# Expert rows of a token summed on TensorE by diagonal matrices instead of on VectorE, in a two-layer mixture-of-experts kernel

## The chip, the cores and the metric

The kernel runs on one core of one Trainium2 chip. The metric is device time in microseconds, lower is better. The core's engines are called PE (TensorE), DVE (VectorE), ACT (ScalarE), POOL (GpSimd) and SP (SyncE, which only issues transfers here).

## The reference, cut to what matters

Two layers run over 512 tokens of 1,024 float32 values. Each ends with a mixture of experts: a router picks 6 of 64 experts per token, each picked expert turns the token's row into an output row, and the token receives the sum of its six rows with six weights, plus the row of a shared expert. The result is gated by `g2` and added to the stream `h`. After the last layer `h` is normalised and written out.

```python
wts = wts / jnp.sum(wts, axis=-1, keepdims=True) * ROUTED_SCALE
...
routed = jax.ops.segment_sum(yb.reshape(P, D), row_tok, num_segments=T + 1)[:T]
shared = (jax.nn.silu(h @ sw_gate) * (h @ sw_up)) @ sw_down
return (routed + shared).astype(h.dtype)
...
h = h + g2 * moe_ffn(...)
...
return rmsnorm(h, final_norm_w)
```

## The kernel before

The 512 tokens are four tiles (`TT = 4`) of 128 tokens, one token per partition. In each layer `experts(l)` runs on every engine. It routes, puts the shared expert's rows in `acc`, and then goes through some 65 blocks of 128 routed rows. POOL gathers the rows of a block, PE multiplies, ACT and DVE split operands in a high and a low part, and POOL scatters the finished rows to the DRAM tensor `rows_of_experts`, six rows to a token. All of these loops are written out in order on each engine, and semaphores hold them together.

When the last block has been scattered, the part that is changed begins. It is called the combine below, and there is one at the end of each layer.

- SP (L467 to L474) loads `yl`, the six rows of each token of a tile, into one of two buffers, as two transfers of three rows each (rows 0 to 2, then rows 3 to 5). The loads of tiles 0 and 1 are issued at once. Those of tiles 2 and 3 wait until the sums of the tile two before are done.
- DVE (L1552 to L1560) adds the rows to `acc`, one after the other, each with the token's weight (L1557), and each instruction waits for the one before. After tile t it runs `variance(t - 1)` (L1543, L1544): two instructions on one column, and in the last layer also the final normalisation of that tile (L1548).
- POOL (L620 to L625) multiplies `acc` by `g2b` and adds it to `h`, for tiles 0 to 2. For tile 3 DVE does both (L1563, L1564).
- ACT (L1177, L1179) squares and sums each finished tile of `h`, and takes the square root that DVE's `variance` asks for.
- PE has nothing to do in the combine.

After layer 0's combine SP loads the weights of layer 1's short convolution (L396), POOL loads rows of constants (L520, L525), and DVE scales `h` (L1570) for PE's transposes (L958). After layer 1's combine SP stores the tiles (L481) and the kernel ends.

Of the kernel before, what the change touches and what calls it, by code (L numbers as in the profile page):

```python
# [6 lines left out]
P = 128  # L7
# [4 lines left out]
KC = D // P  # L12
TT, TC = N // P, NCTX // P
# [6 lines left out]
EXPERTS, TOPK, GROUPS, TOPG = 64, 6, 8, 4  # L20
# [11 lines left out]
HB = 512  # L32
DEPTH = 2
UNIT = KC // 2 * 2 * DE
# [5 lines left out]
def build(nc, a, out, scratch):  # L40
# [7 lines left out]
    with stack:  # L48
# [5 lines left out]
        def region():  # L54

            return ExitStack()
# [146 lines left out]
        rf = region()  # L203
        fTh = rf.enter_context(nc.sbuf_tensor("fTh", [P, KC, N], f32r))
        rf.close()
        raw45 = mm("raw45", [P, 2, UNIT])
        rf = region()
        rw = rf.enter_context(nc.sbuf_tensor("rw", [P, KC, EXPERTS], f32))
# [53 lines left out]

        PER = {"f_done": TT, "f_stored": 16 * TT, "fT_ps": KC, "fT_out": KC, "lg_ps": 1, "sc_out": 1, "st_ps": 1, "f_var": TT, "f_std": TT, "rt": 1,
               "rk_in": 1, "rk_ps": 1, "places": 1, "hot": 2 * TT * TOPK, "hot_used": TT * TOPK, "tables": 4, "be_ps": 1, "rconst_in": 32,
               "rw_hi": 1, "rw_lo": 1, "fT_hi": KC, "comb": TT * TOPK, "hfin": TT - 1, "hlast": 1, "n_var": TT, "n_std": TT, "gated": TT - 1,
               **{f"yl_in{b}{part}": 16 * TT // 2 for b in range(2) for part in range(2)}}
        L = {name: [sem(name)] * DEPTH for name in PER}
        at = lambda l, name, n: PER[name] * l + n
# [78 lines left out]
        def _(sp):  # L347
# [50 lines left out]
            def experts(l):  # L398
# [69 lines left out]
                sp.sem_inc(s["fence"], 1)  # L468
                for t in range(TT):
                    if t >= 2:  # L470
                        sp.wait_ge(s["comb"], at(l, "comb", TOPK * (t - 1)))
                    for part in range(2):
                        k3 = slice(part * TOPK // 2, (part + 1) * TOPK // 2)
                        sp.dma_start(yl[:, t % 2, k3, :], Y3[l][:, t, k3, :]).then_inc(s[f"yl_in{t % 2}{part}"], 16)  # L474
# [11 lines left out]
        def _(pool):  # L486
# [35 lines left out]
            def load_ffn_rows(l):  # L522
                load_row(l, SH2, b2b, ab_in)
                load_row(l, SC2, a2b, ab_in)
                pool.dma_start(nrow[:, :], a["norm_ffn_w"][l:l + 1, :].partition_broadcast(P).rearrange("p a d -> p (a d)")).then_inc(ab_in, 16)  # L525
# [40 lines left out]
            def experts(l):  # L566
                s = {k: v[l] for k, v in L.items()}
                pool.wait_ge(h_new, 2 * TT * (l + 1))
                if l + 1 < DEPTH:
                    load_row(l + 1, G1, g1b, g1_in)  # L570
                def settled(name, value):

                    pool.wait_ge(s[name], value)
                    pool.sem_inc(s["fence"], 1)


                pool.wait_ge(kr_copy, 2)
                cn = Counts(pool, l)
                for u in range(3):
                    settled("whd" if u == 2 else "whg", 2 * cn.shared_split(u))  # L580
                    nc.gpsimd.tensor_tensor(wl[:, u, :], raw(u), wh[:, u, :].bitcast(f32), ALU.subtract).then_inc(s["w_d" if u == 2 else "w_gu"], 1)
                pool.wait_ge(s["tables"], at(l, "tables", 4))
                pool.wait_ge(s["f_stored"], at(l, "f_stored", 16 * TT))
                last = pool.value_load(last_loop_pair[0:1, 2 * l:2 * l + 1], min_val=10, max_val=MAXP - 2) + 1

                def gather(b, i, behind):
                    if behind:
                        settled("x_used", cn.n(b, i - 1) + 1)
                    nc.gpsimd.tensor_copy(xid[:, b:b + 1], ttab[:, bass.ds(2 * i + b, 1)]).then_inc(s["x_id"], 1)  # L589
                    settled("x_id", cn.n(b, i) + 1)  # L590


                    nc.gpsimd.indirect_dma_start(  # L593
                        xg[:, b, :], None, F_dram[l][:, :], bass.IndirectOffsetOnAxis(ap=xid[:, b:b + 1], axis=0),
                        bounds_check=N - 1, oob_is_err=False).then_inc(s[f"x_in{b}"], 16)

                def scatter(b, i, behind):
                    if behind:
                        settled(f"yw{b}", 16 * (i + cn.off))
                    nc.gpsimd.tensor_copy(yid[:, b:b + 1], vtab[:, bass.ds(2 * i + b, 1)]).then_inc(s["y_id"], 1)  # L600
                    settled("y_id", cn.n(b, i) + 1)
                    settled("ye0", cn.block(b, i))
                    settled("ye1", cn.block(b, i))
                    nc.gpsimd.indirect_dma_start(  # L604
                        Y_dram[l][:, :], bass.IndirectOffsetOnAxis(ap=yid[:, b:b + 1], axis=0), yo[:, b, :], None,
                        bounds_check=N * 8 - 1, oob_is_err=False).then_inc(s[f"yw{b}"], 16)

                def step(b, i, first=False, last=False, last_pair=False):
                    if not last_pair:
                        gather(b, i + 1, True)  # L610
                    if not first:
                        pb, pi = prior(b, i)
                        scatter(pb, pi, behind=not (type(pi) is int and pi == 0))

                for b in range(2):
                    gather(b, 0, False)
                run_blocks(pool, last, step)
                scatter(1, last, True)

                pool.wait_ge(g2_in, 16 * (l + 1))  # L620
                for t in range(TT - 1):
                    pool.wait_ge(s["comb"], at(l, "comb", TOPK * (t + 1)))
                    nc.gpsimd.tensor_tensor(acc[:, t, :], acc[:, t, :], g2b[:, :], ALU.mult).then_inc(s["gated"], 1)
                    pool.wait_ge(s["gated"], at(l, "gated", t + 1))
                    nc.gpsimd.tensor_tensor(h[:, t, :], h[:, t, :], acc[:, t, :], ALU.add).then_inc(s["hfin"], 1)  # L625

            experts(0)
            load_ffn_rows(1)
            pool.wait_ge(L["hlast"][0], 1)
            load_row(1, G2, g2b, g2_in)  # L630
            experts(1)

# [2 lines left out]
        def _(pe):  # L635
# [202 lines left out]
            def experts(l):  # L838
# [108 lines left out]
                hidden_T(1, cn.block(1, last))  # L947
                down(1, cn.block(1, last), cn.split(1, last, 2))

            experts(0)  # L950

            for k in range(KC):
# [30 lines left out]
        def _(act):  # L983
# [187 lines left out]
            def next_norm(l):  # L1171

                s = {k: v[l] for k, v in L.items()}
                for t in range(TT):
                    name = "hfin" if t + 1 < TT else "hlast"
                    act.wait_ge(s[name], at(l, name, t % (TT - 1) + 1))
                    nc.scalar.activation(acc[:, t, :], h[:, t, :], ACT.Square, accum_out=ssq[:, t:t + 1]).then_inc(sq_done, 1)  # L1177
                    act.wait_ge(s["n_var"], at(l, "n_var", t + 1))
                    nc.scalar.activation(rstd[:, t:t + 1], rstd[:, t:t + 1], ACT.Sqrt).then_inc(s["n_std"], 1)  # L1179
# [38 lines left out]
        def _(dve):  # L1218
# [7 lines left out]
            def link(ins):  # L1226

                mark(ins)
                dve.wait_ge(chain, steps[0])
# [148 lines left out]
            def experts(l):  # L1378
# [158 lines left out]
                    unit(0, 0, u)  # L1537
                run_blocks(dve, last, step)
                hidden_lo(1, cn.block(1, last))
                def variance(t):  # L1540

                    dve.wait_ge(sq_done, 2 * TT + TC + 2 * TT * l + t + 1)
                    link(V.tensor_scalar(rstd[:, t:t + 1], ssq[:, t:t + 1], 1.0 / D, EPS, ALU.mult, ALU.add))  # L1543
                    V.reciprocal(rstd[:, t:t + 1], rstd[:, t:t + 1]).then_inc(s["n_var"], 1)  # L1544
                    if l + 1 == DEPTH:
                        dve.wait_ge(s["n_std"], at(l, "n_std", t + 1))
                        dve.wait_ge(fw_in, 16)
                        V.scalar_tensor_tensor(h[:, t, :], h[:, t, :], rstd[:, t:t + 1], b2b[:, :], ALU.mult, ALU.mult).then_inc(fin_o, 1)  # L1548


                dve.wait_ge(s["ye0"], cn.tile(TT - 1))
                for t in range(TT):  # L1552
                    for k in range(TOPK):
                        if k % (TOPK // 2) == 0:
                            name = f"yl_in{t % 2}{k // (TOPK // 2)}"
                            dve.wait_ge(s[name], at(l, name, 16 * (t // 2 + 1)))
                        V.scalar_tensor_tensor(acc[:, t, :], yl[:, t % 2, k, :], wts[:, t, k:k + 1], acc[:, t, :], ALU.mult, ALU.add).then_inc(s["comb"], 1)  # L1557
                        dve.wait_ge(s["comb"], at(l, "comb", TOPK * t + k + 1))
                    if t:
                        variance(t - 1)  # L1560

                dve.wait_ge(g2_in, 16 * (l + 1))
                link(V.tensor_tensor(acc[:, TT - 1, :], acc[:, TT - 1, :], g2b[:, :], ALU.mult))  # L1563
                V.tensor_tensor(h[:, TT - 1, :], h[:, TT - 1, :], acc[:, TT - 1, :], ALU.add).then_inc(s["hlast"], 1)  # L1564
                variance(TT - 1)

            experts(0)
# [73 lines left out]
```

## Time and profile before

| | us |
|---|---|
| median of 3 runs | 2197.64 |
| lowest and highest run | 2195.64, 2199.49 |
| the profiled execution | 2198.09 |
| its span, first to last instruction | 2196.3 |
| layer 0's combine, first load of `yl` issued to `variance(3)` done | 1159.9 to 1214.8 |
| layer 1's combine, first load of `yl` issued to last normalisation done | 2133.1 to 2193.2 |

The profile is of one execution. A busy time is the time an engine spent in instructions. A wait is put down to the instruction that released it. PE's clock is shown as the share of full speed that was granted: 1.0 is 2.4 GHz and 0.5 is 1.2 GHz.

### The profile page before, as it was taken

The numbers are of one execution on the slowest core, as the hardware profiler recorded it, in microseconds if no ns is written. First come the engines' busy times: TensorE is split into PE (matmuls) and PEld (weight loads), VectorE is DVE, ScalarE is ACT, GpSimd is POOL, SyncE is SP. The second block draws the span as 40 slices with busy tenths as digits, with TensorE's granted clock in tenths as the row PEclk, the third lists the DMA queues.
The fourth block names the chain that finished last, engine by engine and source line by source line (L and its number), as shares of the span: only waits on it lengthen the run. The fifth ranks groups of instructions, "written<-read, shape, count | busy, mean of one in ns | idle before, by whom it ended". The sixth has DMA issues, their size and how long they took to land.

```text
span 2196.3 us, 31763 instructions
## 1 busy us (share of the span) xinstructions
PE 1930.8 (88%) x8950; PEld 1478.0 (67%) x8950; DVE 1637.3 (75%) x2170; ACT 1296.7 (59%) x1930; POOL 502.0 (23%) x614
## 2 busy tenths in 40 slices
PE   3988999887999999999990799977999999999960
PEld 1534555366888888888870587466888888888850
DVE  0105896456999999999987443366999999999968
ACT  2203334123888888888871321023888888888851
POOL 3000001021333333333323000021333333333313
PEclk8999999988999999999995799988999999999985
DMA  6424555016999999999988231025999999999955
GB/s 253 139 76 193 192 192 202 33 78 237 362 379 386 390 378 370 375 373 367 379 312 308 87 87 29 7 95 202 366 366 369 387 398 388 384 382 385 367 196 215
DMA packets 186145, 586.55 MB, mean 267 GB/s; under 512 B 41317, under 2 KB 75189, under 8 KB 160880
## 3 DMA queue, kind: packets, MB, share of 16 engines
q1 hardware_dynamic: 145664, 529.52, 64.8%
q0 software_dynamic: 40432, 56.40, 7.1%
q8 instruction: 28, 0.46, 0.1%
q14 instruction: 21, 0.17, 0.0%
HBM read 597.20 MB, written 74.55 MB: 306 GB/s over the span
## 4 chain that ended last, share of the span: by engine, by line
PE 84%; DVE 10%; ACT 2%; DMA 2%; issue 1%; POOL 0%; SPq 0%; DVEq 0%; ACTq 0%; POOLq 0%
PE pp L640 19%; PE pp L642 19%; PE pp L641 19%; PE pp L932 5%; PE pp L817 5%; DVE acc L1557 4%; PE pp L711 3%; PE pp L791 2%; PE pp L652 2%; PE pp L764 1%; PE pp L876 1%; PE pp L695 1%; PE pp L784 1%; PE pp L917 1%; DMA hc<-in_ctx 1%
## 5 line engine op out<-in xcount | busy, mean ns | idle before, releaser
L1389 DVE TENSOR_TENSOR wl<-adaw,wh 128x1024 fp32r<-128x1024 f32 x520 | 613.5, 1220 | 42.0 <-ACT wh L1094 41.4
L1094 ACT ACTIVATE wh<-adaw 128x1024 fp32r<-128x1024 f32 x532 | 541.0, 1086 | 12.9 <-PE pp L642 12.9
L640 PE MATMUL pp<-wh,xTh 128*128 128x512 f32 x1040 | 419.7, 404 | 8.2 <-DVE wl L1389 8.2
L641 PE MATMUL pp<-wl,xTh 128*128 128x512 f32 x1040 | 409.0, 393 | 0.0
L642 PE MATMUL pp<-wh,xTl 128*128 128x512 f32 x1040 | 408.3, 393 | 0.0
L1389 DVE TENSOR_TENSOR wl<-raw,wh 128x1024 fp32r<-128x1024 f32 x260 | 307.1, 1222 | 39.0 <-ACT wh L1094 38.8
L604 POOL DMA_INDIRECT rows_of_experts<-yo,yid x130 | 133.3, 1026 | 718.6 <-ACT yo L1146 707.1
L1094 ACT ACTIVATE wh<-raw 128x1024 fp32r<-128x1024 f32 x260 | 263.7, 1082 | 0.0
L640 PE MATMUL pp<-wh,hTh 128*128 128x512 f32 x552 | 231.9, 420 | 18.9 <-DVE hTl L1402 10.0
L640 PEld LDWEIGHTS pp<-wh,xTh 128*128 128x128 f32 x1040 | 198.4, 191 | 46.4 <-issue 4.3
L642 PEld LDWEIGHTS pp<-wh,xTl 128*128 128x128 f32 x1040 | 197.0, 189 | 42.2
L1138 ACT ACTIVATE xTh<-pp 128x512 fp32r<-128x512 f32 x260 | 141.2, 595 | 139.9 <-PE pp L932 139.9
L641 PEld LDWEIGHTS pp<-wl,xTh 128*128 128x128 f32 x1040 | 197.6, 190 | 36.4
L642 PE MATMUL pp<-wh,hTl 128*128 128x512 f32 x552 | 220.4, 399 | 0.0
L641 PE MATMUL pp<-wl,hTh 128*128 128x512 f32 x552 | 218.2, 395 | 0.0
L593 POOL DMA_INDIRECT xg<-rows_for_experts,xid x130 | 147.9, 1138 | 117.8 <-POOL xid L589 105.8
L1518 DVE TENSOR_TENSOR xTl<-pp,xTh 128x512 fp32r<-128x512 f32 x260 | 166.0, 677 | 2.1 <-ACT xTh L1138 2.1
L932 PEld LDWEIGHTS pp<-ident,xg 128*128 128x128 f32 x1040 | 136.7, 192 | 10.7 <-DMA xg<-rows_for_experts,xid 0.3
L932 PE MATMUL pp<-ident,xg 128*128 128x128 f32 x1040 | 137.2, 275 | 0.0
L640 PEld LDWEIGHTS pp<-wh,hTh 128*128 128x128 f32 x552 | 106.5, 193 | 38.2 <-issue 10.5
L642 PEld LDWEIGHTS pp<-wh,hTl 128*128 128x128 f32 x552 | 105.7, 191 | 24.2
L641 PEld LDWEIGHTS pp<-wl,hTh 128*128 128x128 f32 x552 | 106.6, 193 | 17.8
(285 smaller groups left out, 2675.1 us busy)
## 6 DMA issues: line engine op xcount, KB each, us to landing
adaw<-in_exp_w_gate SPq DMA_DIRECT2D x195, 512.0 KB, 5.4
adaw<-in_exp_w_up SPq DMA_DIRECT2D x195, 512.0 KB, 6.8
adaw<-in_exp_w_down SPq DMA_DIRECT2D x65, 1024.0 KB, 7.4
raw<-in_exp_w_down SPq DMA_DIRECT2D x65, 1024.0 KB, 7.4
adaw<-in_ada_w SPq DMA_DIRECT2D x22, 2048.0 KB, 7.4
raw<-in_exp_w_gate SPq DMA_DIRECT2D x65, 512.0 KB, 4.8
raw<-in_exp_w_up SPq DMA_DIRECT2D x65, 512.0 KB, 6.8
yl<-rows_of_experts SPq DMA_DIRECT2D x16, 1536.0 KB, 9.7
```

Source lines behind the costliest of these rows:

```text
L593: nc.gpsimd.indirect_dma_start(xg[:, b, :], None, F_dram[l][:, :], bass.IndirectOffsetOnAxis(ap=xid[:, b:b + 1], axis=0), bounds_check=N - ...
L604: nc.gpsimd.indirect_dma_start(Y_dram[l][:, :], bass.IndirectOffsetOnAxis(ap=yid[:, b:b + 1], axis=0), yo[:, b, :], None, bounds_check=N * ...
L640: mmul(o, lh, rh, start=start, stop=False)
L641: mmul(o, lh, rl, start=False, stop=False)
L642: return mmul(o, ll, rh, start=False, stop=stop)
L817: ins = mmul(bank(base + n % 2), left(k, t), wv[:, k, half * HB:(half + 1) * HB], start=(k == 0), stop=(k == KC - 1))
L932: ins = nc.tensor.transpose(bank(g)[:, k * P:(k + 1) * P], xg[:, b, kk:D:KC], ident[:, :])
L1094: nc.scalar.activation(wh[:, u, cols], raw(r)[:, cols], ACT.Copy).then_inc(s["whd" if u == 2 else "whg"], 1)
L1138: nc.scalar.activation(xTh[:, b, g * KC // 2:(g + 1) * KC // 2, :].rearrange("p k n -> p (k n)"), bank(g), ACT.Copy).then_inc(s["x_hi"], 1)
L1389: ins = V.tensor_tensor(wl[:, u, cols], raw(r)[:, cols], wh[:, u, cols].bitcast(f32), ALU.subtract)
L1518: V.tensor_tensor(xTl[:, b, part, :].rearrange("p k n -> p (k n)"), bank(g), xTh[:, b, part, :].rearrange("p k n -> p (k n)").bitcast(f32) ...
L1557: V.scalar_tensor_tensor(acc[:, t, :], yl[:, t % 2, k, :], wts[:, t, k:k + 1], acc[:, t, :], ALU.mult, ALU.add).then_inc(s["comb"], 1)
```

## The change

PE takes over four of the six rows of each token. For each tile and each of the rows 0, 1, 3 and 4, DVE first builds a 128 by 128 matrix that has the tokens' weights on its diagonal (`diag`, 16 of them in all, made from `ident`). PE multiplies it with the rows in `yl`, in float32, and accumulates the four products in PSUM (`pp`), in two halves of 512 columns: eight products of 128x512 a tile. DVE still adds rows 2 and 5 with L1557's instruction, then adds the PSUM sum to `acc`, multiplies by `g2b` and adds to `h`, for all four tiles. POOL does nothing for the combine. SP's loads of tiles 2 and 3 wait for DVE's two sums and for PE's products of the tile two before. POOL's loads of constants after layer 0's combine wait for DVE's last row sum there, and its load of `g2b` for the last tile of `h`. `variance(t - 1)` now runs after `h` of tile t is written.

```diff
@@ region
+        gap_d = rf.enter_context(nc.sbuf_tensor("gap_d", [P, UNIT], f32))
+        diag = rf.enter_context(nc.sbuf_tensor("diag", [P, TT * 4, P], f32))
@@ sync, experts
                     if t >= 2:
-                        sp.wait_ge(s["comb"], at(l, "comb", TOPK * (t - 1)))
+                        sp.wait_ge(s["comb"], at(l, "comb", 2 * (t - 1)))
+                        sp.wait_ge(s["cps"], at(l, "cps", t - 1))
@@ gpsimd
-                pool.wait_ge(g2_in, 16 * (l + 1))
-                for t in range(TT - 1):
-                    pool.wait_ge(s["comb"], at(l, "comb", TOPK * (t + 1)))
-                    nc.gpsimd.tensor_tensor(acc[:, t, :], acc[:, t, :], g2b[:, :], ALU.mult).then_inc(s["gated"], 1)
-                    pool.wait_ge(s["gated"], at(l, "gated", t + 1))
-                    nc.gpsimd.tensor_tensor(h[:, t, :], h[:, t, :], acc[:, t, :], ALU.add).then_inc(s["hfin"], 1)
             experts(0)
+            pool.wait_ge(L["comb"][0], 2 * TT)
             load_ffn_rows(1)
-            pool.wait_ge(L["hlast"][0], 1)
+            pool.wait_ge(L["hfin"][0], TT)
             load_row(1, G2, g2b, g2_in)
@@ tensor, experts
+                pe.wait_ge(s["diag"], at(l, "diag", 1))
+                for t in range(TT):
+                    if t >= 2:
+                        pe.wait_ge(s["hfin"], at(l, "hfin", t - 1))
+                    for j, k in enumerate((0, 1, 3, 4)):
+                        if j % 2 == 0:
+                            name = f"yl_in{t % 2}{j // 2}"
+                            pe.wait_ge(s[name], at(l, name, 16 * (t // 2 + 1)))
+                        for half in range(2):
+                            ins = mmul(pp[t % 2][:, half * HB:(half + 1) * HB], diag[:, 4 * t + j, :], yl[:, t % 2, k, half * HB:(half + 1) * HB], start=(j == 0), stop=(j == 3))
+                    ins.then_inc(s["cps"], 1)
@@ vector, experts
                 hidden_lo(1, cn.block(1, last))
+                dve.wait_ge(s["w_d"], cn.split(1, last, 2))
+                for t in range(TT):
+                    for j, k in enumerate((0, 1, 3, 4)):
+                        ins = V.tensor_scalar(diag[:, 4 * t + j, :], ident[:, :], wts[:, t, k:k + 1], None, ALU.mult)
+                ins.then_inc(s["diag"], 1)
...
-                for t in range(TT):
-                    for k in range(TOPK):
-                        if k % (TOPK // 2) == 0:
-                            name = f"yl_in{t % 2}{k // (TOPK // 2)}"
-                            dve.wait_ge(s[name], at(l, name, 16 * (t // 2 + 1)))
+                dve.wait_ge(g2_in, 16 * (l + 1))
+                for t in range(TT):
+                    for part, k in enumerate((2, 5)):
+                        name = f"yl_in{t % 2}{part}"
+                        dve.wait_ge(s[name], at(l, name, 16 * (t // 2 + 1)))
                         V.scalar_tensor_tensor(acc[:, t, :], yl[:, t % 2, k, :], wts[:, t, k:k + 1], acc[:, t, :], ALU.mult, ALU.add).then_inc(s["comb"], 1)
-                        dve.wait_ge(s["comb"], at(l, "comb", TOPK * t + k + 1))
+                        dve.wait_ge(s["comb"], at(l, "comb", 2 * t + part + 1))
+                    dve.wait_ge(s["cps"], at(l, "cps", t + 1))
+                    link(V.tensor_tensor(acc[:, t, :], acc[:, t, :], pp[t % 2][:, :], ALU.add))
+                    link(V.tensor_tensor(acc[:, t, :], acc[:, t, :], g2b[:, :], ALU.mult))
+                    V.tensor_tensor(h[:, t, :], h[:, t, :], acc[:, t, :], ALU.add).then_inc(s["hfin"], 1)
                     if t:
                         variance(t - 1)
-
-                dve.wait_ge(g2_in, 16 * (l + 1))
-                link(V.tensor_tensor(acc[:, TT - 1, :], acc[:, TT - 1, :], g2b[:, :], ALU.mult))
-                V.tensor_tensor(h[:, TT - 1, :], h[:, TT - 1, :], acc[:, TT - 1, :], ALU.add).then_inc(s["hlast"], 1)
                 variance(TT - 1)
```

## Rows read from the trace of the kernel before

**Rows 1.** The page: share of the span, then the chain that ended last.

```profile
PE 1930.8 (88%) x8950; PEld 1478.0 (67%) x8950; DVE 1637.3 (75%) x2170; ACT 1296.7 (59%) x1930; POOL 502.0 (23%) x614
...
PE 84%; DVE 10%; ACT 2%; DMA 2%; issue 1%; POOL 0%; SPq 0%; DVEq 0%; ACTq 0%; POOLq 0%
```

**Rows 2.** Windows over both combines: first wait, then sums, of layer 0, then 1.

```profile
core 0: us, PE busy (x) PEld busy (x) DVE busy (x) ACT busy (x) POOL busy (x), PEclk, DMA share, GB/s
...
1159.90:1166.60 6.70, 0.00 (x0) 0.00 (x0) 0.01 (x1) 0.00 (x0) 0.00 (x0) 0.50 0.86 331
1166.60:1213.20 46.60, 0.00 (x0) 0.00 (x0) 45.61 (x32) 5.34 (x10) 19.28 (x9) 0.50 0.93 324
2133.10:2139.20 6.10, 0.00 (x0) 0.00 (x0) 0.00 (x0) 0.00 (x0) 0.00 (x0) 0.50 0.84 320
2139.20:2193.20 54.00, 0.00 (x0) 0.00 (x0) 50.63 (x38) 6.69 (x13) 17.64 (x6) 0.50 0.56 226
```

**Rows 3.** Chain of waits inside layer 0's combine: start, length, instruction.

```profile
1173.20 1.30 DVE acc L1557
...
1174.52 1.30 DVE acc L1557
...
1175.84 3.25 DVE acc L1557
...
1179.12 3.25 DVE acc L1557
...
1182.40 1.29 DVE acc L1557
```

**Rows 4.** Timeline around them, and layer 0's end: start, length, idle before.

```profile
1174.64 3.36 POOL L623 TENSOR_TENSOR acc<-acc,g2b 128x1024 f32<-128x1024 f32 x1 [16.55 <-DVE acc L1557]
1178.08 3.20 POOL L625 TENSOR_TENSOR h<-h,acc 128x1024 f32<-128x1024 f32 x1
...
1211.98 1.22 DVE L1564 TENSOR_TENSOR h<-h,acc 128x1024 f32<-128x1024 f32 x1
1213.24 1.06 ACT L1177 ACTIVATE acc<-h 128x1024 f32<-128x1024 f32 x1 [2.18 <-DVE h L1564]
...
1214.61 0.16 DVE L1544 RECIPROCAL rstd<-rstd 128x1 f32<-128x1 f32 x1
```

**Rows 5.** Timeline of layer 1's combine: its lead, one normalisation beside POOL, its end.

```profile
2123.66 0.42 DVE L1402 TENSOR_TENSOR hTl<-pp,hTh 128x256 fp32r<-128x256 f32 x1
...
2159.64 2.84 DVE L1548 SCALAR_TENSOR_TENSOR h<-h,rstd,b2b 128x1024 f32<-128x1024 f32 x1 [0.27 <-ACT rstd L1179]
...
2191.29 0.15 DVE L1543 TENSOR_SCALAR rstd<-ssq 128x1 f32<-128x1 f32 x1 [1.22 <-ACT acc L1177]
...
2191.92 1.28 DVE L1548 SCALAR_TENSOR_TENSOR h<-h,rstd,b2b 128x1024 f32<-128x1024 f32 x1 [0.27 <-ACT rstd L1179]
```

**Rows 6.** The loads of `yl` (L474): four together and their landings, then a later pair.

```profile
L474 SPq DMA_DIRECT2D yl<-rows_of_experts x4: 320/387/435, 1159.9 to 1161.6; - x4
...
DMA to landing us min/median/max: 6.6/11.4/15.9
...
1174.51 0.80 SPq L474 DMA_DIRECT2D yl<-rows_of_experts  x2
...
DMA to landing us min/median/max: 8.1/9.8/11.4
```

**Rows 7.** Windows of 2 us while `yl` is loaded, layer 0 twice, layer 1 once.

```profile
1168.00:1170.00 2.00, 0.00 (x0) 0.00 (x0) 1.97 (x2) 0.00 (x0) 0.00 (x0) 0.50 1.03 436
...
1176.00:1178.00 2.00, 0.00 (x0) 0.00 (x0) 2.00 (x1) 0.00 (x0) 2.00 (x1) 0.50 0.83 225
...
2140.00:2142.00 2.00, 0.00 (x0) 0.00 (x0) 1.93 (x3) 0.00 (x0) 0.00 (x0) 0.50 1.01 430
```

**Rows 8.** Float32 products of 128x512: 128 at full clock, then three in a window at half clock.

```profile
L817 PE MATMUL pp<-adaw,oT x128: 592/592/668, 1367.9 to 1422.5; 128*128 128x512 f32 x128
...
L817 PE MATMUL pp<-adaw,catT x3: 1057/1057/1057, 381.2 to 382.9; 128*128 128x512 f32 x3
```

**Rows 9.** PE's busy time and granted clock in windows (us, busy, clock, DMA).

```profile
380.00:381.00 1.00, 0.60 (x1) 0.81 0.00 0
382.00:383.00 1.00, 1.00 (x3) 0.50 0.00 0
384.00:385.00 1.00, 1.00 (x3) 0.98 0.00 0
...
1222.00:1224.00 2.00, 1.47 (x6) 0.50 0.57 166
...
1504.00:1508.00 4.00, 2.02 (x9) 1.00 1.02 396
```

**Rows 10.** DVE's groups by shape: busy, mean ns of one.

```profile
L1518 DVE TENSOR_TENSOR xTl<-pp,xTh 128x512 fp32r<-128x512 f32 x260 | 166.0, 677 | 2.1 <-ACT xTh L1138 2.1
...
L1484 DVE TENSOR_SCALAR hot_s<-place_row,slotf 128x128 f32<-128x128 f32 x48 | 13.4, 280 | 6.5 <-PE pp L917 6.5
...
L1357 DVE TENSOR_TENSOR acc<-acc,b2b 128x1024 f32<-128x1024 f32 x8 | 9.8, 1225 | 0.3
```

**Rows 11.** The short convolution's weights (L396), issued behind layer 0's last loads of `yl`.

```profile
L396 SPq DMA_DIRECT2D w<-in_od_w_in x6: 587/1737/5470, 1187.2 to 1199.8; - x6
...
DMA to landing us min/median/max: 7.2/7.9/12.1
```

More of the change, by code:

```diff
@@ L205, in build @@
         rf.close()
+        rf = region()
+        gap_d = rf.enter_context(nc.sbuf_tensor("gap_d", [P, UNIT], f32))
+        diag = rf.enter_context(nc.sbuf_tensor("diag", [P, TT * 4, P], f32))
+        rf.close()
         raw45 = mm("raw45", [P, 2, UNIT])
@@ L264, in build @@
                "rk_in": 1, "rk_ps": 1, "places": 1, "hot": 2 * TT * TOPK, "hot_used": TT * TOPK, "tables": 4, "be_ps": 1, "rconst_in": 32,
-               "rw_hi": 1, "rw_lo": 1, "fT_hi": KC, "comb": TT * TOPK, "hfin": TT - 1, "hlast": 1, "n_var": TT, "n_std": TT, "gated": TT - 1,
+               "rw_hi": 1, "rw_lo": 1, "fT_hi": KC, "comb": 2 * TT, "hfin": TT, "n_var": TT, "n_std": TT, "diag": 1, "cps": TT,
                **{f"yl_in{b}{part}": 16 * TT // 2 for b in range(2) for part in range(2)}}
@@ L1174, in next_norm @@
                 for t in range(TT):
-                    name = "hfin" if t + 1 < TT else "hlast"
-                    act.wait_ge(s[name], at(l, name, t % (TT - 1) + 1))
+                    act.wait_ge(s["hfin"], at(l, "hfin", t + 1))
                     nc.scalar.activation(acc[:, t, :], h[:, t, :], ACT.Square, accum_out=ssq[:, t:t + 1]).then_inc(sq_done, 1)
```

## The prediction

> **What bounds the kernel now.** I read the page first. PE is busy for 88% of the span and carries 84% of the chain that ended last; DVE carries 10% [rows 1]. That share of DVE is worth reading by place, because the edit touches only the two combines. The windows show them: PE does nothing there, its clock stands at 0.50, and DVE is busy for 45.6 of 46.6 us in layer 0 and 50.6 of 54.0 us in layer 1 [rows 2]. Before each lies a wait for the first load of `yl`, 6.7 and 6.1 us. So both combines are wholly on the path, and DVE ends last in them.
>
> The chain inside the combine shows what DVE's time is made of. A row sum takes 1.30 us, and the next starts 1.32 us later. But two in a row take 3.25 us [rows 3]. The timeline says what runs beside them: POOL's two instructions on the tile before, 1174.6 to 1181.3 [rows 4]. The pattern repeats behind tiles 0, 1 and 2, so there are six long sums in layer 0. In layer 1 the second stretch beside POOL meets a normalisation as well, 2.84 us against 1.28 us for the last one, which has no POOL beside it [rows 5].
>
> **The loads.** A load is 1.5 MB. The four issued together land from 6.6 us after the first issue (1166.5) to 15.9 us after the last (1177.5), so one follows another by (1177.5 - 1166.5) / 3 = 3.7 us [rows 6], at 430 to 436 GB/s [rows 7]. Eight loads need 29.6 us; even without waits the last cannot land before 1166.5 + 7 x 3.7 = 1192.4 in layer 0, and 2139.2 + 25.9 = 2165.1 in layer 1.
>
> **What the change removes.** 16 of 24 row sums per layer, POOL's six instructions, and with these the long instructions on DVE: 6 x (3.25 - 1.30) = 11.7 us in layer 0. That gain needs no faster engine, only an idle POOL.
>
> **What it adds, on DVE.** Sixteen diagonal matrices per layer. The nearest row is a 128x128 instruction with a column operand, 0.28 us [rows 10], so 4.5 us. DVE ends its last work before the wait at 2124.1 and the first load lands at 2139.2 [rows 2, 5], so 2124.1 + 4.5 = 2128.6 is hidden, and would cost 4.5 us if that gap were gone. The wait on `w_d` is for DVE's own earlier instruction: nothing. Per tile, three instructions of 1,024 columns: two from SBUF at 1.24 us a step (1211.98 to 1213.24 with its handoff [rows 4]; 1.225 alone [rows 10]) and one that reads PSUM. No row has a PSUM read of that width. Two reads of 512 at 0.68 us would be 1.35 us, the SBUF form 1.22 us [rows 10]; I take 1.29. A tile's DVE work is 2 x 1.32 + 1.29 + 2 x 1.25 = 6.4 us.
>
> **What it adds, on PE.** Four products per load. At full clock 128 such products start over 54.6 us, 0.43 us each; at half clock three start 0.85 us apart [rows 8]. So a load costs PE 1.7 or 3.4 us, always below the 3.7 us by which loads follow one another, and PE adds only a tail behind the last load. Which clock? After a pause products start slowly and the clock is back at 0.98 some 3 to 4 us later; gappy work shows both 0.50 (busy 1.47 of 2 us) and 1.00 (2.02 of 4 us) [rows 9]. PE would be busy over 90% of the time while slow and under half while fast. I take the middle, 2.6 us, and keep both ends.
>
> The Trainium skill (FP8 and Floating Point Precision, TensorE Precision Notes) speaks against this change: "True FP32: 4 passes through PE array". If four passes meant four times 512 columns, a product would take 0.85 us at full clock, not the 0.43 us of the row. What that would do is the last rival below.
>
> **SP and POOL queues.** SP's load of tile 2 was issued at 1174.51, when six sums were done [rows 6]. Now it waits for the later of DVE's second sum (second load 1170.2 + 1.4 = 1171.6) and PE (1170.2 + 1.7 or 3.4, +0.3 = 1172.2 or 1173.9). Issue to first data is 6.6 - 3.7 = 2.9 us, so data flows from 1175.1 to 1176.8, before the queue runs dry at 1177.5. In the trace before, an issue at 1174.51 did not quite keep the queue full: the rate dipped to 225 GB/s and the load landed at 1182.6, not 1181.2 [rows 6, 7]. Up to 1.4 us may be lost twice; I charge 0.7 once. Behind these loads on SP stand the convolution's weights, issued from 1187.2, landing within 7 to 12 us [rows 11]. They move to about 1181, and ACT needs the first at about 1201, not 1214.9. Covered; up to 2 us if POOL's three loads, now released near 1195, press on them. On PE nothing is queued behind its new waits that could have started: its next work needs DVE's scaled `h`.
>
> **The sum, layer 0.** It is bound by the loads. Last landing 1192.4, PE 2.6, handoffs 0.2, DVE's three instructions 3.8, ACT's square and the two small instructions behind it (1213.24 to 1214.78: 1.7 with handoff): 1200.7. Before 1214.8. Gain 14.1, less the 0.7 for the queue: 13.4.
>
> **The sum, layer 1.** It becomes bound by DVE. The fourth load lands at 2139.2 + 11.1 = 2150.3, PE is done with tile 1 at 2150.3 + 2.6 + 0.2 = 2153.1, and `h` of tile 1 is written 3.8 later, at 2156.9. From there DVE never waits: tiles 2 and 3 are 2 x 6.4 = 12.8, and four times `variance` with its normalisation, each from 2191.29 to 2193.20 = 1.9 [rows 5], is 7.6. End 2177.3, before 2193.2: gain 15.9. The last tile's load lands at about 2165, PE ends by 2168.5, DVE reaches that wait after 2170: covered. The final store is unchanged.
>
> Together 29.3 us. The profiled execution's own time was 2198.09 us, its span 2196.3; 2198.1 - 29.3 = 2168.8. The median of the runs is 0.45 us lower, so I forecast **2168.3 us**.
>
> **Its own range.** PE fast throughout: 0.85 us better in each layer. Slow: as much worse. PSUM read at 1.22 or 1.35: four of them on the path, 0.3 us either way. Queue: 0 to 2.8 us against my 0.7. Weights late: 0 to 2. That gives 2168.3 - 1.7 - 0.3 - 0.7 = 2165.6 to 2168.3 + 1.7 + 0.3 + 2.1 + 2 = 2174.4.
>
> **The rivals.**
>
> *A. The long row sums are not POOL's doing.* If something else, say the loads, made them long, DVE would keep them. For it: they fall while loads run. Against it: most short ones do too, and all long ones lie beside POOL [rows 3, 4]. If half of a layer's new 8 row sums and 12 other wide instructions were long, DVE would carry 10 x 1.95 = 19.5 us more in each, of which layer 0's waits for loads hide about 10. Time 2168.3 + 9.5 + 19.5 = 2197.3, no change. Chance 3%.
>
> *B. Loads and PE interlock.* If PE releases a buffer late enough, the queue runs dry on every reissue. It decides from a release later than 1177.5 - 2.9 = 1174.6 in layer 0; slow products plus a slow start reach 1173.9, so it is near. Each of two gaps then costs some 2 us in layer 0, and perhaps 1 in layer 1, where DVE's chain hides the rest: 2174 to 2178. Chance 12%.
>
> *C. It is better than that.* PE's work could keep the clock up, so that layer 1's first transposes and products, which start at 0.50 [rows 9], run faster for some 3 us, with PE fast in both combines: 2162 to 2165. Against it: PE idles for about 8 us between its last product and the transposes. Chance 10%.
>
> *D. The other side: products with diagonal matrices cost twice the row's, four passes of 512 columns.* At half clock one would take 1.7 us, eight 13.6 us a tile. PE would be the bound: 1166.5 + 4 x 13.6 = 1220.9, DVE's rest 5.5 more, 1226.4 against 1214.8 before: 11.6 us slower, and layer 1 2139.2 + 54.4 + 3.8 + 1.3 + 1.9 = 2200.6 against 2193.2, 7.4 slower: 2217. It turns slower from a product of about 1.35 us on. The rows speak against it, since they are float32 by float32 of this very shape [rows 8]. By the rule of the Trainium skill's page FP8 and Floating Point Precision it would come out this way. Chance 2%.
>
> **Chances and range.** The forecast's mechanism within its own range holds 73%. With B's lower part and C's upper part, 2163 to 2175.5 holds about 8 in 10. A measurement of this kernel tells about 0.2%, 4.4 us, from no change. The forecast, B and C are all faster by more than that, A is the same, D slower: faster 0.95, same 0.03, slower 0.02.
>
> **What would show it.** No DVE row sum over 1.35 us. DVE's wait in layer 0 goes to loads or PE, not in layer 1 after tile 1. Products 0.43 or 0.85 us apart. Loads of `yl` back to back at about 430 GB/s, tile 2's issued near 1173. Sixteen matrices at about 0.28 us, done 10 us before the first load. Combine ends near 1201 and 14 + 16 us earlier in all. It would be wrong if the PSUM read or the products were dearer than rows of this shape, or if loads slowed down with PE reading `yl` beside them.

## The result and the profile after

The changed kernel takes 2172.89 us (median of 4 runs, 2170.07 to 2175.53), beside 2198.07 us (4 runs, 2195.64 to 2199.49) of the kernel before. The ratio is 0.9884, 95% interval 0.9871 to 0.9897: 25.2 us faster. The forecast was 2168.3, 29.3 us faster. The direction was right and the time lies in the range, but 4 us of the forecast gain are missing, and most of them have one cause, the price of PE's products.

The page of the changed kernel, shares of the span and then the chain that ended last:

```profile
PE 1994.3 (92%) x9078; PEld 1502.4 (69%) x9078; DVE 1603.2 (74%) x2190; ACT 1295.7 (60%) x1930; POOL 466.6 (21%) x602
...
PE 87%; DVE 6%; DMA 3%; ACT 2%; issue 1%; POOL 0%; SPq 0%; POOLq 0%; DVEq 0%; ACTq 0%
```

DVE's share of the chain fell from 10% to 6% [rows 1]; PE's and the loads' rose. Its windows over the two combines, as in [rows 2]:

```profile
1160.60:1167.30 6.70, 0.00 (x0) 0.00 (x0) 0.00 (x0) 0.00 (x0) 0.00 (x0) 0.50 0.87 330
1167.30:1205.40 38.10, 31.63 (x64) 12.83 (x64) 25.67 (x28) 6.16 (x12) 2.20 (x4) 0.90 1.00 363
2124.00:2130.00 6.00, 0.00 (x0) 0.00 (x0) 0.00 (x0) 0.00 (x0) 0.00 (x0) 0.50 0.87 324
2130.00:2170.60 40.60, 31.03 (x64) 12.99 (x64) 30.74 (x32) 6.36 (x13) 0.00 (x0) 0.88 0.75 298
```

Two things are to be seen. DVE, which was busy nearly throughout, is now busy for 25.7 of 38.1 us in layer 0. And PE shows 64 instructions per layer and 31 us of work, where the change's loops make 4 tiles x 4 rows x 2 halves = 32 products.

DVE's and PE's groups by shape tell the prices:

```profile
L1574 DVE SCALAR_TENSOR_TENSOR acc<-yl,wts,acc 128x1024 f32<-128x1024 f32 x16 | 20.5, 1281 | 30.7 <-DMA yl<-rows_of_experts 30.5
L1579 DVE TENSOR_TENSOR h<-h,acc 128x1024 f32<-128x1024 f32 x8 | 9.8, 1225 | 0.3
...
L1577 DVE TENSOR_TENSOR acc<-acc,pp 128x1024 f32<-128x1024 f32 x8 | 9.8, 1221 | 14.0 <-PE pp L959 14.0
L1554 DVE TENSOR_SCALAR diag<-ident,wts 128x128 f32<-128x128 f32 x32 | 6.4, 279 | 0.0
```

```profile
L959 PE MATMUL pp<-yl,diag 128*128 128x512 f32 x128 | 62.7, 646 | 23.4 <-DMA yl<-rows_of_experts 23.3
```

No row sum is long any more, the add from PSUM costs 1.22 us, and 16 diagonal matrices take 3.2 us in the gap ahead of the loads. PE's line has 128 instructions for 64 products in both layers.

The chain of waits in layer 0 shows where the time now goes:

```profile
1160.59 6.66 DMA yl<-rows_of_experts
...
1167.39 16.90 PE pp L959 x32
...
1184.35 7.75 DMA yl<-rows_of_experts
...
1192.24 3.67 PE pp L959 x8
...
1195.93 3.71 PE pp L959 x8
...
1199.74 1.23 DVE acc L1577
```

PE works on tiles 0 and 1 without a pause, 16.9 us. Behind each of the last two landings (1192.1 and 1195.9) lie 3.7 us of PE, where the forecast had 2.6. The same for layer 1, where DVE takes over the chain at 2147.0:

```profile
2123.96 6.02 DMA yl<-rows_of_experts
...
2130.12 16.81 PE pp L959 x32
...
2147.02 1.23 DVE acc L1577
```

Set against the forecast's own steps, in us from each layer's first issue of a load:

| | forecast | measured |
|---|---|---|
| layer 0: last landing | 32.5 | 35.3 |
| its PE tail and handoff | 2.8 | 3.8 |
| the rest, to `variance(3)` | 5.5 | 5.7 |
| allowance for the queue | 0.7 | in the first line |
| layer 0 in all (before: 54.9) | 41.5 | 44.8 |
| layer 1: fourth landing | 17.2 | 17.1 |
| PE done with tile 1 | 20.0 | 23.0 |
| DVE from there to the end | 24.2 | 23.6 |
| layer 1 in all (before: 60.1) | 44.2 | 46.6 |

So in these two profiles the combines gained 10.1 and 13.5 us, 23.6 in all, and were forecast to gain 29.3. The profiled executions as wholes lie 22.6 us apart (2198.09 and 2175.53, the slowest of the changed kernel's four); the medians lie 25.2 apart. What lies between the combines, from the start of ACT's last square in layer 0 to layer 1's first issue, took 919.8 us before and 920.1 after: the convolution's weights and POOL's loads, for which the forecast's range had up to 2 us, cost nothing that can be seen.

### The profile page after: what moved, and what is told of

Its sections match the earlier page's. It is cut to its first block, busy times and chain, and to the rows that moved or that the text cites. A ratio compares the mean times of both kernels' runs of the same rounds, so it can differ in the third digit from the quotient of the medians.

```text
span 2173.7 us, 32035 instructions
## 1 busy us (share of the span) xinstructions
PE 1994.3 (92%) x9078; PEld 1502.4 (69%) x9078; DVE 1603.2 (74%) x2190; ACT 1295.7 (60%) x1930; POOL 466.6 (21%) x602
## 4 chain that ended last, share of the span: by engine, by line
PE 87%; DVE 6%; DMA 3%; ACT 2%; issue 1%; POOL 0%; SPq 0%; POOLq 0%; DVEq 0%; ACTq 0%
PE pp L640 20%; PE pp L642 19%; PE pp L641 19%; PE pp L932 5%; PE pp L817 5%; PE pp L711 3%; PE pp L791 2%; PE pp L652 2%; PE pp L959 2%; PE pp L764 1%; PE pp L876 1%; PE pp L695 1%; PE pp L784 1%; DMA yl<-rows_of_experts 1%; PE pp L917 1%
## 5 line engine op out<-in xcount | busy, mean ns | idle before, releaser
L1400 DVE TENSOR_TENSOR wl<-adaw,wh 128x1024 fp32r<-128x1024 f32 x520 | 613.5, 1220 | 42.1 <-ACT wh L1106 41.5
L1400 DVE TENSOR_TENSOR wl<-raw,wh 128x1024 fp32r<-128x1024 f32 x260 | 307.1, 1222 | 39.1 <-ACT wh L1106 38.9
L640 PE MATMUL pp<-wh,hTh 128*128 128x512 f32 x552 | 231.9, 420 | 19.0 <-DVE hTl L1413 10.2
L642 PEld LDWEIGHTS pp<-wh,hTl 128*128 128x128 f32 x552 | 105.9, 192 | 24.2
```

The lines of the kernel that those rows point to most:

```text
L640: mmul(o, lh, rh, start=start, stop=False)
L642: return mmul(o, ll, rh, start=False, stop=stop)
L1400: ins = V.tensor_tensor(wl[:, u, cols], raw(r)[:, cols], wh[:, u, cols].bitcast(f32), ALU.subtract)
```

## The experiments

Each ratio is against the kernel before, run beside it on the same chip. The kernel before took 2195.64 to 2198.07 us on them, so small differences between rows are judged by the ratios. "Last square" below is the start of the last of ACT's instructions that square and sum a tile of `h` in a layer.

| run | median us | before us | ratio, 95% interval |
|---|---|---|---|
| the change | 2172.89 | 2198.07 | 0.9884, 0.9871 to 0.9897 |
| e1_pool_idle | 2188.66 | 2196.07 | 0.9969, 0.9957 to 0.9981 |
| e2_pool_gates | 2175.97 | 2196.07 | 0.9911, 0.9897 to 0.9924 |
| e3_half_columns | 2166.15 | 2196.07 | 0.9862, 0.9847 to 0.9877 |
| e4_warm_pe | 2172.04 | 2196.07 | 0.9888, 0.9872 to 0.9903 |
| e5_double_products | 2225.90 | 2195.64 | 1.0133, 1.0116 to 1.0150 |
| e6_three_rows | 2173.35 | 2195.64 | 0.9903, 0.9887 to 0.9920 |
| e7_free_by_part | 2171.55 | 2195.64 | 0.9893, 0.9876 to 0.9909 |
| e8_all_three | 2173.52 | 2195.64 | 0.9889, 0.9872 to 0.9907 |
| e9_warm_and_by_part | 2169.65 | 2197.41 | 0.9875, 0.9859 to 0.9892 |
| e10_changed_again | 2171.26 | 2197.41 | 0.9882, 0.9865 to 0.9898 |

### POOL idle, PE idle

The kernel before, with the gating moved from POOL to DVE and nothing else:

```diff
-                    nc.gpsimd.tensor_tensor(acc[:, t, :], acc[:, t, :], g2b[:, :], ALU.mult).then_inc(s["gated"], 1)
-                    pool.wait_ge(s["gated"], at(l, "gated", t + 1))
-                    nc.gpsimd.tensor_tensor(h[:, t, :], h[:, t, :], acc[:, t, :], ALU.add).then_inc(s["hfin"], 1)
...
+                    link(V.tensor_tensor(acc[:, t, :], acc[:, t, :], g2b[:, :], ALU.mult))
+                    V.tensor_tensor(h[:, t, :], h[:, t, :], acc[:, t, :], ALU.add).then_inc(s["hfin"], 1)
```

> The kernel before with one part of the change: POOL does nothing in the combine, DVE does all six row sums and the gating of all four tiles; PE still does nothing there. Theory 1 (the 3.25 us row sums are POOL's doing, and the loss is on DVE): no row sum over 1.35 us; a tile is 6 x 1.32 + 2.5 = 10.4 us, so layer 0's combine ends about 3 us earlier and layer 1's about 5 us: 8 us below the kernel before, near 2190. Rival A (something else makes them long): twelve long sums stay, DVE carries 15 us of gating on top, 2210 or more.

Measured: 7.4 us faster. Its row sums, 48 of them, minimum, median and maximum in ns:

```profile
L1552 DVE SCALAR_TENSOR_TENSOR acc<-yl,wts,acc x48: 1266/1285/1286, 1167.3 to 2177.3; 128x1024 f32<-128x1024 f32 x48
```

None is long, though the loads run beside them as before. Rival A is refuted: the long sums were POOL's doing. Giving DVE 15 us more work made the kernel faster.

### POOL gates, PE sums

The change without POOL's part. `diag` counts POOL's instructions here, and `comb` DVE's add from PSUM too:

```diff
+                    nc.gpsimd.tensor_tensor(acc[:, t, :], acc[:, t, :], g2b[:, :], ALU.mult).then_inc(s["diag"], 1)
+                    pool.wait_ge(s["diag"], at(l, "diag", t + 2))
+                    nc.gpsimd.tensor_tensor(h[:, t, :], h[:, t, :], acc[:, t, :], ALU.add).then_inc(s["hfin"], 1)
...
-                    link(V.tensor_tensor(acc[:, t, :], acc[:, t, :], pp[t % 2][:, :], ALU.add))
+                    V.tensor_tensor(acc[:, t, :], acc[:, t, :], pp[t % 2][:, :], ALU.add).then_inc(s["comb"], 1)
+                    if t + 1 == TT:
```

> The changed kernel, but POOL again multiplies by g2 and adds to h for tiles 0 to 2 (DVE only for tile 3): PE's part of the change without POOL's. Theory 1: DVE's instructions beside POOL are long again, 3.2 us instead of 1.3, some four to six per layer; layer 0 is bound by loads and PE and hides most, layer 1 loses 6 x 1.9 - 7.5 = 4: 2173 to 2180. If PE's taking over the sums were the whole gain and POOL's share nothing: 7.5 us of work leave DVE in layer 1, 2166.

Measured: 2175.97. It is slower than the changed kernel by 0.9911 / 0.9884, 0.27%, with intervals that just meet. The timeline of its layer 1 has the collision back, on a normalisation and on a row sum:

```profile
2155.61 2.97 DVE L1571 SCALAR_TENSOR_TENSOR h<-h,rstd,b2b 128x1024 f32<-128x1024 f32 x1 [0.27 <-ACT rstd L1196]
2157.58 3.20 POOL L630 TENSOR_TENSOR h<-h,acc 128x1024 f32<-128x1024 f32 x1
2158.51 4.68 DVE L1580 SCALAR_TENSOR_TENSOR acc<-yl,wts,acc 128x1024 f32<-128x1024 f32 x2
```

Two sums in 4.68 us instead of 2.6. So POOL's idleness is worth 7 us alone and, by the medians, some 5 us on top of PE's part (near the edge of what can be told); PE's taking over four rows is the larger share, some 18 to 20 of the 25 us.

### The price of a product: half, and double

Half the columns; the other half of each product is left out of the sum:

```diff
-mmul(pp[t % 2][:, half * HB:(half + 1) * HB], diag[:, 4 * t + j, :], yl[:, t % 2, k, half * HB:(half + 1) * HB], ...)
+mmul(pp[t % 2][:, half * HB:half * HB + HB // 2], diag[:, 4 * t + j, :], yl[:, t % 2, k, half * HB:half * HB + HB // 2], ...)
```

> The changed kernel with products of 256 columns instead of 512: the other half of the columns of rows 0, 1, 3 and 4 is left out of the sum. Theory 2 (the step that failed is the price of a float32 product: it is two instructions, 0.43 us each at full clock and 0.85 at half, so 0.86 and 1.7 us, and the forecast counted one): halving the columns gives PE just the price that was forecast, so the time is the forecast 2168, 4 to 5 us below the changed kernel: tile 0's buffer is free 3 us earlier, the loads do not run dry, and the tail behind the last load is 1.7 us shorter. Rival (loads are slow to restart whatever PE does, or the reads of yl by PE slow them): 2172 to 2173.

Measured: 2166.15, ratio 0.9862, 29.9 us below the kernel before, where the forecast had 29.3. Giving PE the price that was forecast gives the time that was forecast. In layer 0 the chain's tail behind the last load is 2.01 us instead of 3.71:

```profile
1179.47 12.33 DMA yl<-rows_of_experts
1191.85 2.01 PE pp L959 x8
...
1193.95 1.23 DVE acc L1577
```

Tile 0's buffer was free at 1172.7 in place of 1177.4, and the last load landed 32.6 us after the first issue, the forecast's 32.5. The sum hides a split. From first issue to last square layer 0 took 38.9 us (about 40 by the forecast's steps, 43.3 in the changed kernel) and layer 1 42.5 (about 41, and 43.4). In layer 1 the fourth load landed 18.3 us after the first issue instead of 17.1, and PE's clock had fallen to 0.50 after a pause of 3.0 us, so that the work behind that load took 3.79 us, near the forecast's slow bound of 3.4:

```profile
2120.00 16.95 DMA yl<-rows_of_experts
2136.95 0.04 issue
2137.00 3.79 PE pp L959 x8
```

This run also halves what PE reads of `yl`, so it alone doesn't separate price from contention. The next does, since it doubles reads and work while the loads' rate can be watched:

```diff
                         for half in range(2):
+                            mmul(pp[2 + t % 2][:, half * HB:(half + 1) * HB], diag[:, 4 * t + j, :], yl[:, t % 2, k, half * HB:(half + 1) * HB], start=(j == 0), stop=(j == 3))
                             ins = mmul(pp[t % 2][:, half * HB:(half + 1) * HB], ...)
```

> The changed kernel with every product made twice, the first one into an unused PSUM tensor, so that PE's work in the combine is doubled. Theory 2 (a product is two instructions of 0.43 us; PE at 3.43 us a load lies just under the 3.7 us of the loads): PE becomes the bound, 8 x 1.71 = 13.7 us a tile; each combine ends 3 (slow start) + 54.9 + 3.9 + 1.9 = 64 us after its first load lands, 25 us later than in the changed kernel: 2220 to 2226, slower than the kernel before. If a product were one instruction of 0.43 us, as forecast, a doubled product would just fit under the loads and this would be within 4 us of the changed kernel.

Measured: 2225.90, 30 us slower than the kernel before. The chain of waits of this kernel (L959 is the added product, L960 the one that counts) shows each product as two instructions, 1.71 us a product while the clock is at half and 0.86 us after:

```profile
1169.85 1.71 PE pp L960 x2
...
1171.56 1.71 PE pp L959 x2
...
1174.40 0.86 PE pp L959 x2
...
1175.26 0.86 PE pp L960 x2
```

PE was busy for 58.1 of 58.3 us in layer 0, with 128 instructions for 64 products:

```profile
1167.70:1226.00 58.30, 58.10 (x128) 25.32 (x128) 21.45 (x21) 4.92 (x9) 1.67 (x3) 0.95 0.74 261
```

A product at the forecast price would have fitted under the loads even when doubled. The second load landed 3.7 us after the first, as without the extra reads. The loads are therefore not what made this run slow. Whether PE's reads ever delay one is left open below.

### The slow start

```diff
                 pe.wait_ge(s["diag"], at(l, "diag", 1))
+                for _ in range(48):
+                    mmul(bank(5)[:, 0:P], before[:, :], ones[:, :], start=True, stop=True)
```

> The changed kernel plus 48 float32 products of 128x128 on PE into an unused bank while it waits for the first load of yl, to have its clock up when the real ones start. Theory 3 (of the shortfall, the slow clock of the first seven instructions is one part): granted clock 1.0 from the first product on, tile 0 summed 2.7 us earlier, tiles 2 loaded without the queue running dry, 2 to 2.5 us gained in each layer, 2168 to 2169. Rival (PE's tail and the loads decide, the start does not matter): 2173, same as the changed kernel.

Measured: 2172.04, ratio 0.9888: no gain that can be told. The clock did what was wanted, 1.00 from the start in both layers, against 0.50 in the changed kernel (us, PE and PEld busy, then DVE, ACT, POOL, clock, DMA):

```profile
1169.00:1171.00 2.00, 2.00 (x11) 1.36 (x11) 1.10 (x1) 0.00 (x0) 0.00 (x0) 1.00 1.07 455
```

Tile 0 was summed 7.4 us after the first landing instead of 10.2, and tile 2's loads were issued 14.1 us after the first load instead of 16.9. But the landing did not follow. First the changed kernel, then this one: issue of the pair, time from issue to landing.

```profile
L479 SPq DMA_DIRECT2D yl<-rows_of_experts x2: 320/370/419, 1177.5 to 1177.9; - x2
...
DMA to landing us min/median/max: 6.7/8.5/10.2
```

```profile
L479 SPq DMA_DIRECT2D yl<-rows_of_experts x2: 319/370/420, 1177.3 to 1177.7; - x2
...
DMA to landing us min/median/max: 8.2/9.9/11.6
```

Issued earlier, it landed 8.2 us later rather than 6.7, since the load ahead of it in the queue, the fourth, had itself landed late (18.6 us after the first issue, 17.6 in the changed kernel). The two cancel in good part, and theory 3 as stated falls: it expected 2 to 2.5 us in each layer, and the start alone is worth 0.6 us in layer 0 and 1.4 in layer 1 by these profiles (first issue to last square: 43.3 to 42.7, 43.4 to 42.0).

### Three rows on PE

```diff
-for j, k in enumerate((0, 1, 3, 4)):
+for j, k in enumerate((0, 1, 3)):
...
-                    for part, k in enumerate((2, 5)):
+                    for n, (part, k) in enumerate(((0, 2), (1, 4), (1, 5))):
```

> The changed kernel with three rows of a token on PE (0, 1, 3) and three on DVE (2, 4, 5). Theory 2 (PE's tail behind each load and its slow start cost the 5 us that the forecast missed): layer 0 gains 2 to 3 us (PE's tail after a last load is 1.7 instead of 3.4 us and DVE's two sums 2.6), layer 1, where DVE's chain is long, loses about 1.7: 2171 to 2173, no change clear of noise. Rival (layer 0 is bound by loads alone, DVE's third sum is paid in full): 2175 or more.

Measured: 2173.35, ratio 0.9903: no change clear of noise, as theory 2 said, and just above its 2171 to 2173. From first issue to last square layer 0 takes 42.7 us (43.3 with four rows), a gain of 0.6 where 2 to 3 were expected, and layer 1 45.2 (43.4), a loss of 1.8 where 1.7 was expected. So this time says little for the theory.

### Buffers freed by part

```diff
-                    if t >= 2:
-                        sp.wait_ge(s["comb"], at(l, "comb", 2 * (t - 1)))
-                        sp.wait_ge(s["cps"], at(l, "cps", t - 1))
                     for part in range(2):
+                        if t >= 2:
+                            sp.wait_ge(s["comb"], at(l, "comb", 2 * (t - 2) + part + 1))
+                            sp.wait_ge(s["cps"], at(l, "cps", 2 * (t - 2) + part + 1))
...
-                    ins.then_inc(s["cps"], 1)
+                        if j in (1, 3):
+                            ins.then_inc(s["cps"], 1)
```

> The changed kernel, but SP reloads rows 0 to 2 of a buffer as soon as these are summed, and rows 3 to 5 when those are. Theory 4 (rival B: buffers come free so late that the queue of loads runs dry): tile 2's first load is issued some 3.5 us earlier and its data follow tile 1's without a gap; layer 0's last landing moves from 35.3 us after the first issue to about 33, and the kernel to about 2170. Rival (a reissue has its own delay, or PE sets the pace): landing and time as in the changed kernel.

Measured: 2171.55, ratio 0.9893, not told from the changed kernel. The transfer did as theory 4 said: tile 2's first load was issued at 1173.2 and landed 8.7 us later, at 1181.9, exactly 3.7 us behind tile 1's last (1178.2), and layer 0's last landing moved from 35.3 to 33.2 us after the first issue.

```profile
L479 SPq DMA_DIRECT2D yl<-rows_of_experts x1: 320/320/320, 1173.2 to 1173.2; - x1
...
DMA to landing us min/median/max: 8.7/8.7/8.7
```

But the chain then holds PE alone, all 64 instructions of layer 0 in a row:

```profile
1166.58 30.61 PE pp L959 x64
...
1197.29 1.23 DVE acc L1578
```

The dry queue was real (rival B), and behind it stood PE: 64 instructions of 0.43 us are 27.5 us, and the slow start adds 3. From first issue to last square layer 0 took 41.6 us in place of 43.3, and layer 1 43.7 in place of 43.4: there the fourth load landed 18.4 us after the first issue instead of 17.1, and nothing was gained.

### All together, two ways

Three rows on PE, freed by part, 48 products ahead. The lines are those of the three edits above, with the waits counted for three sums a tile:

> Candidate: three rows on PE, buffers freed by part, and PE kept warm by 48 products ahead of the first load. If slow start, tail and dry queue all cost: layer 0 4 to 5 us, layer 1 1 to 2 us better than the changed kernel, 2167. If loads have a floor that none of the three moves: 2171 to 2173.

Measured: 2173.52, ratio 0.9889, no better. Four rows, freed by part, 48 products ahead; and beside it the changed kernel unaltered:

> Candidate: the changed kernel (four rows on PE) with PE kept warm and the buffers freed by part. In the run that freed by part, tile 2's load followed without a gap but PE then ran without a pause to the end of layer 0, having started slow; in the run with a warm PE the queue still paused. Together: layer 0's loads without a gap, PE done 3.6 us after the last landing, last square about 40.5 to 41 us after the first issue of layer 0 (43.3 in the changed kernel, 41.6 and 42.7 with one part each), layer 1 about 42 (43.4): 3 to 4 us below the changed kernel in this call, 2168. If loads have a floor of their own, 1 to 2 us below it at most.

> The changed kernel once more, unaltered, on the same chip as the candidate, so that the two can be told apart by less than the spread between chips: 2170 to 2174, ratio to the kernel before 0.988 to 0.989. The intervals inside its combines are expected as in its first profile, 43.3 and 43.4 us from first issue to last square, within 1 us.

Measured: 2169.65 (2168.14 to 2170.72) against 2171.26 (2170.78 to 2171.86) for the changed kernel beside it on the same chip: 1.6 us, with runs that do not overlap, but ratios (0.9875 and 0.9882) whose intervals do. First issue to last square is 41.3 us in both layers, against 43.6 and 44.0 in the changed kernel's second profile. Its windows in layer 0 (last wait, tile 0, the rest) show the clock up throughout:

```profile
1158.00:1166.00 8.00, 7.88 (x71) 7.69 (x69) 0.00 (x0) 0.00 (x0) 0.00 (x0) 1.00 0.77 289
1166.00:1174.00 8.00, 7.39 (x16) 2.88 (x16) 3.04 (x3) 0.00 (x0) 0.00 (x0) 1.00 1.01 426
1174.00:1196.60 22.60, 22.08 (x48) 8.62 (x48) 18.41 (x19) 4.92 (x9) 0.70 (x2) 1.00 1.05 389
```

This is the best version of the study, by a gain at the edge of what can be told. Less than the profiles' 5 us arrives in the median. Part of that is the stretch between the combines, which nothing here touches: from layer 0's last square to layer 1's first issue it took 920.1 and 915.9 us in two profiles of the same changed kernel, and 917.9 in this one.

## Why the prediction was right, and which term was off

**What bounds the combines** was read rightly: they lay wholly on the path, and what DVE lost there came out of the total.

**What the change removes** held. e1 shows that the long row sums were POOL's doing and that an idle POOL alone is worth 7 us; the changed kernel has none over 1.285 us.

**DVE's new work** held. The add from PSUM takes 1.22 us where 1.29 was taken (bounds 1.22 and 1.35), DVE's chain in layer 1 23.6 us against 24.2, and the matrices 3.2 against 4.5 us, hidden in the gap.

**PE's new work is the term that was mis-sized.** The step said: "At full clock 128 such products start over 54.6 us, 0.43 us each". The 128 of [rows 8] are instructions. The loops of L817's helper make 4 tiles x 2 halves x 8 slices = 64 products a layer, and the profile has 128 lines for them, as it has 128 for the change's 64. A float32 product is two instructions in this profile: 0.86 us at full clock, 1.71 at half (e5), not 0.43 and 0.85. A load costs PE 3.4 us at full clock and 6.8 at half, not 1.7 and 3.4. The range's bounds for it were therefore both too low: its slow bound, 3.4, is what a load costs at full clock. What it cost: a PE tail of 3.8 instead of 2.8 us in layer 0, tile 1 summed 3.0 us later in layer 1, and buffers that came free late. Of those 3.0 us the slow start at the true price is the larger part: with PE's clock up from the start (e4) ACT's square of tile 1 started 2.2 us earlier. e3, which gives PE the forecast price, lands within 1 us of the forecast gain, and e5, which doubles PE's work, is as slow as the true price makes it.

The rule of the Trainium skill (FP8 and Floating Point Precision, TensorE Precision Notes), that true float32 is four passes through the array, was weighed and set aside on the strength of the misread row. This case's trace agrees with it: 0.86 us at 2.4 GHz is about 2,060 cycles, four times 512 columns (2,048).

**SP's queue.** The forecast put tile 0's release at 1172.2 to 1173.9 and rival B's threshold at 1174.6. With the true price the pair was issued at 1177.5, 16.9 us after the first issue where the threshold is 14.7, so rival B's mechanism was at work: by the landings (17.6, 23.6, 27.4 and 31.5 us after the first issue, 3.7 apart when nothing is missing) the queue stood still for 2.3 us at the first reissue and for 0.4 at the second, the last landing was 2.8 us late, and e7 took 2.1 of them away. The chain shown above goes through it, PE's tiles 0 and 1, then 7.75 us of DMA. Taking it away alone gained nothing that can be told, since PE, slow at its start and at 3.4 us a load against 3.7, stood right behind. B had put the time at 2174 to 2178; the kernel came out between B and the forecast.

**Rival A** is refuted by e1. **Rival C** did not come: PE's clock was still 0.99 to 1.00 at 1203 but fell to 0.50 before layer 1's transposes. **Rival D** had the right price, four passes, at 2% chance, and the wrong clock: it let PE run at half clock throughout, where the clock rose after six microseconds of work and stayed up. With its threshold at 1.35 us a product, the true 0.86 stays on the fast side; e5, at an effective 1.71, ended at 2226, where D had said 2217 for that price. The clock was uncertain, and at the true price it decided between 25 us faster and 19 to 30 slower (an estimate from D's 2217 and e5's 2225.9); the forecast did not see that this hung on it, as it held that PE fitted under the loads at either clock. So it is in part luck that the time fell in the range: the mis-sized term was small only because the clock came up and stayed up.

**What stays open.** Why the loads issued together were late in some runs (the fourth at 18.6 against 17.6 us after the first issue). The delay is always in the third, which landed 4.5 to 5.0 us behind the second instead of 3.7, in 11 of the 20 combines in which PE reads `yl` and in none of the 4 in which it does not (the kernel before and e1). That is a hint that PE's reads can delay a load by about 1 us, and not shown. Open too is what moves the stretch between the combines by up to 4 us from run to run. Whether a third buffer for `yl` would help was not tried.

## What to carry to other kernels

When a price is taken from a group in the profile, hold its count against the loops in the code: if the group has twice as many lines as the code makes products, an operation is two instructions, and its price is twice the row's. Before moving work from one engine to another, ask what the two cost each other while both run: here DVE gained by taking POOL's work, since POOL's two instructions on a tile had stretched two of DVE's from 1.3 to 3.25 us. Where PE's time per load (3.4 us) and the loads' own (3.7) are this close, removing one bound alone gains nearly nothing, as e4 and e7 show; with both removed (e9) each combine was 2.3 to 2.7 us shorter, and the median 1.6 us lower, at the edge of what can be told.

## What the runs showed of the hardware

- A float32 product of 128x512 is two recorded instructions, 0.43 us apart at full clock and 0.85 at half, so 0.86 and 1.71 us.
- PE's clock, at 0.50 when the products began at 1167.4, was at 1.00 by 1174 and stayed there through gaps of up to 1 us between loads, with PE busy 1.76 of 2 us. With half the columns (e3) PE paused for 3.0 us in layer 1, from 2130.3 to 2133.3, and its clock, 1.00 until 2134, stood at 0.50 from 2134.5 to 2140; in layer 0 of that run, with pauses of up to 1.8 us, it stayed at 1.00, and so it did in layer 1 through a later pause of 3.2 us that ended at 2153.4.
- POOL elementwise instructions beside DVE's two-input ones: DVE 3.25 instead of 1.30 us. Beside nothing but transfers at 430 GB/s and PE's reads of the same buffer, DVE's stay at 1.28.
- The loads of `yl` that were queued together landed 3.7 us apart, except that in 11 of the 20 combines with PE reading the buffer the third was 0.8 to 1.3 us late. With every read doubled (e5) it was late in one of two combines, as in the others.
